# A hybrid decoder block: attention's filler jobs spread by VectorE share, start-up loads reordered, and the projection matmuls of the last stage moved one tile later

## The edit

- attend: `weave` is replaced by `spread`. All score chunks of a tile are one body, all other jobs (the selected branch's maxima, the next tile's preparation and window maxima) one filler list in a new order, and filler is placed so that its summed weight, from a table of VectorE shares, keeps step with the chunks; an "Xm" that a chunk group needs is pulled ahead of it.
- The merge weights' load and the store of zeros leave split_keys and are issued in attend after the third q tile's load.
- merge: ScalarE's queue issues the conv taps before x, and the two router loads after the taps have been copied.
- combine: Q of a tile is computed one step later, between the next tile's transposes and its G; the copy of p's transposes comes after the gate's sigmoid.

```diff
@@ split_keys
-        @block.sync
-        def _(sp):
-            load_merge_weights(sp, K, 0)
-            sp.wait_ge(s_z, 1)
-            sp.dma_start(K.y_d[NE * P:, :].rearrange("(b p) n -> p b n", p=P),
-                         K.zero_row[:, :].unsqueeze(1).to_broadcast([P, MAX_BLK - NE, D])).then_inc(K.s_zero, 16)
@@ attention_order
-def weave(a, b):
-    out, n = [], 0
-    for k, x in enumerate(a):
+VECTOR_SHARE = {"M": 7, "C": 8, "low": 10, "norm": 13, "cv": 8, "blocks": 70, "fin": 3}
+
+def spread(body, filler):
+    def share(x):
+        return VECTOR_SHARE.get(x[0], 1)
+    whole = sum(map(share, filler))
+    out, n, done = [], 0, 0
+    for k, x in enumerate(body):
+        if x[0] == "S" and x == score_jobs(*x[1:4])[0]:
+            need = ("Xm",) + x[1:4]
+            while need in filler[n:]:
+                out.append(filler[n])
+                done += share(filler[n])
+                n += 1
         out.append(x)
-        upto = (k + 1) * len(b) // len(a)
-        out += b[n:upto]
-        n = upto
-    return out
+        while n < len(filler) and done * (len(body) - 1) < (k + 1) * whole:
+            out.append(filler[n])
+            done += share(filler[n])
+            n += 1
+    return out + filler[n:]
...
-        seq += weave(score_jobs(t, 0, 0) + score_jobs(t, 0, 1), max_jobs(t, 1, 0))
-        seq += [("fin", t, 1, 0), ("last", t, 0, 0), ("Xm", t, 1, 0), ("last", t, 0, 1)]
-        seq += weave(score_jobs(t, 1, 0), max_jobs(t, 1, 1) + (first(t + 1) if more else []))
-        seq += [("fin", t, 1, 1), ("Xm", t, 1, 1), ("last", t, 1, 0)]
-        seq += weave(score_jobs(t, 1, 1), second(t + 1) if more else [])
-        seq += [("last", t, 1, 1)]
+        body = []
+        for br in range(2):
+            for g in range(NKV):
+                body += score_jobs(t, br, g) + [("last", t, br, g)]
+        filler = []
+        rows = largest(t, 1, 0)
+        if more:
+            filler += rows[:2] + first(t + 1) + rows[2:] + probs(t + 1)
+        else:
+            filler += rows
+        filler += [("Xm", t, 1, 0)] + largest(t, 1, 1)
+        if more:
+            filler += [("blocks", t + 1)]
+        filler += [("Xm", t, 1, 1)]
+        if more:
+            filler += window(t + 1)
+        seq += spread(body, filler)
@@ attention_order, placing
+            while st[0] == "cv" and ("Xo", st[1] - 2) in [x[1] for x in later]:
+                out.append(later.pop(0)[1])
             out.append(st)
@@ attend, SyncE
                 sp.dma_start(qrow[t % 2][:, :, :].rearrange("p h n -> p (h n)"), K.q_d[tile_at(t)]).then_inc(s_q[t % 2], 16)
+                if t == 2:
+                    load_merge_weights(sp, K, 0)
+                    sp.dma_start(K.y_d[NE * P:, :].rearrange("(b p) n -> p b n", p=P),
+                                 K.zero_row[:, :].unsqueeze(1).to_broadcast([P, MAX_BLK - NE, D])).then_inc(K.s_zero, 16)
@@ merge, ScalarE
-            act.dma_start(xt[:, :], x_view[0]).then_inc(s_xl, 16)
             act.dma_start(h2[0:CW, 0:CONV], K.conv_w[0]).then_inc(s_cl, 16)
             act.dma_start(h2[0:NCH, CONV:CONV + P], K.conv_b[0].rearrange("(c p) -> c p", p=P)).then_inc(s_cl, 16)
+            act.dma_start(xt[:, :], x_view[0]).then_inc(s_xl, 16)
             act.dma_start(wa[:, :, :], K.w_attn_out[0].rearrange("(k p) n -> p k n", p=P)).then_inc(s_wa, 16)
             act.dma_start(wc[:, :, :], K.w_conv_out[0].rearrange("(k p) n -> p k n", p=P)).then_inc(s_wc, 16)
             act.dma_start(wo[:, :, :], K.w_out[0].rearrange("(k p) n -> p k n", p=P)).then_inc(s_wo, 16)
+            act.wait_ge(s_ct, 1)
+            nc.scalar.copy(cwT[:, :, :], T[0][:, :, 0:CW])
+            nc.scalar.copy(cbT[:, :], T[0][:, 0, 64:64 + NCH]).then_inc(s_cte, 1)
             act.dma_start(wr[:, :, 0:NG], K.w_router_group[0].rearrange("(k p) n -> p k n", p=P)).then_inc(s_wo, 16)
             act.dma_start(wr[:, :, NG:NL], K.w_router_expert[0].rearrange("(k p) n -> p k n", p=P))\
                 .then_inc(s_wo, 16)
-            act.wait_ge(s_ct, 1)
-            nc.scalar.copy(cwT[:, :, :], T[0][:, :, 0:CW])
-            nc.scalar.copy(cbT[:, :], T[0][:, 0, 64:64 + NCH]).then_inc(s_cte, 1)
@@ combine, ScalarE
-                    act.wait_ge(s_t, 3 * j + 1)
-                    nc.scalar.copy(pT[:, :, :], TP[:, 0:KP, :]).then_inc(s_hT, 1)
...
                     nc.scalar.activation(gt[:, :], gt[:, :], ACT.Sigmoid).then_inc(s_gs, 1)
+                if now:
+                    if last:
+                        act.wait_ge(s_q, 2 * j)
+                    nc.scalar.copy(pT[:, :, :], TP[:, 0:KP, :]).then_inc(s_hT, 1)
@@ combine, TensorE
-                pe.wait_ge(s_hT, 3 * j + 1)
-                wait_if(pe, s_gm, 2 * j)
-                for b in range(2):
-                    for k in range(KP):
-                        lastt = nc.tensor.matmul(Q[b][:, :], pT[:, k, :], wp[:, k, ts(b, 512)],
-                                                 start=(k == 0), stop=(k == KP - 1))
-                    lastt.then_inc(s_q, 1)
-                pe.wait_ge(s_hT, 3 * j + 3)
...
+                if last:
+                    pe.wait_ge(s_hT, 3 * j)
+                    pe.wait_ge(s_gm, 2 * j)
+                    for b in range(2):
+                        for k in range(KP):
+                            lastt = nc.tensor.matmul(Q[b][:, :], pT[:, k, :], wp[:, k, ts(b, 512)],
+                                                     start=(k == 0), stop=(k == KP - 1))
+                        lastt.then_inc(s_q, 1)
+                if now:
+                    pe.wait_ge(s_hT, 3 * j + 2)
+                    if last:
+                        pe.wait_ge(s_ga, 2 * j)
...
@@ combine, VectorE
                     for b in range(2):
+                        dve.wait_ge(s_q, 2 * (j - 1) + b + 1)
                         nc.vector.tensor_tensor(gt[:, ts(b, 512)], Q[b][:, :], gt[:, ts(b, 512)],
                                                 ALU.mult).then_inc(s_gm, 1)
```

More of the change, by code:

```diff
@@ L601, in split_keys @@
         S = Sems(nc, ctx, "s")
-        s_b, s_a, s_z = S("high"), S("done"), S("zeroed")
+        s_b, s_a = S("high"), S("done")
         block = ctx.enter_context(nc.Block())
@@ L611, in _ @@
                 nc.scalar.copy(K.keyA[0:HD, g, :], K.keyB[0:HD, g, :].bitcast(F32))
-        @block.sync
-        def _(sp):
-            load_merge_weights(sp, K, 0)
-            sp.wait_ge(s_z, 1)
-            sp.dma_start(K.y_d[NE * P:, :].rearrange("(b p) n -> p b n", p=P),
-                         K.zero_row[:, :].unsqueeze(1).to_broadcast([P, MAX_BLK - NE, D])).then_inc(K.s_zero, 16)
         @block.vector
         def _(dve):
-            nc.vector.memset(K.zero_row[:, :], 0.0).then_inc(s_z, 1)
+            nc.vector.memset(K.zero_row[:, :], 0.0)
             for g in range(NKV):
@@ L678, in first, with probs, largest, window @@
         return [("Q", t, 0), ("low", t, 0), ("Q", t, 1), ("low", t, 1), ("C", t, 0), ("C", t, 1)]
[L680 to L684, removed]
+    def probs(t):
+        return [("norm", t, 0), ("norm", t, 1), ("Xc", t, 0), ("Xc", t, 1), ("cv", t)]
+    def largest(t, br, g):
+        return max_jobs(t, br, g) + [("fin", t, br, g)]
+    def window(t):
+        return ([("Xb", t)] + largest(t, 0, 0) + largest(t, 0, 1) + [("Xm", t, 0, 0), ("Xm", t, 0, 1)])
+    seq = first(0) + probs(0) + [("blocks", 0)] + window(0)
     for t in range(NT):
         more = t + 1 < NT
-        seq += weave(score_jobs(t, 0, 0) + score_jobs(t, 0, 1), max_jobs(t, 1, 0))
-        seq += [("fin", t, 1, 0), ("last", t, 0, 0), ("Xm", t, 1, 0), ("last", t, 0, 1)]
-        seq += weave(score_jobs(t, 1, 0), max_jobs(t, 1, 1) + (first(t + 1) if more else []))
-        seq += [("fin", t, 1, 1), ("Xm", t, 1, 1), ("last", t, 1, 0)]
-        seq += weave(score_jobs(t, 1, 1), second(t + 1) if more else [])
-        seq += [("last", t, 1, 1)]
+        body = []
[15 more added lines that the diff above has]
+        seq += spread(body, filler)
     out, pend, later = [], [], []
@@ L1905, in step @@
             def step(j, now, last):
-                if not now:
-                    return
-                pe.wait_ge(s_ld, 32 * j + 32)
-                for k in range(KP):
[L1910 to L1915, removed]
-                    lastt.then_inc(s_t, 1)
@@ L1917, in step @@
-                if isinstance(j, int) and j == 0:
-                    pe.wait_ge(K.s_wpl, 32)
-                pe.wait_ge(s_hT, 3 * j + 1)
-                wait_if(pe, s_gm, 2 * j)
-                for b in range(2):
-                    for k in range(KP):
-                        lastt = nc.tensor.matmul(Q[b][:, :], pT[:, k, :], wp[:, k, ts(b, 512)],
-                                                 start=(k == 0), stop=(k == KP - 1))
-                    lastt.then_inc(s_q, 1)
-                pe.wait_ge(s_hT, 3 * j + 3)
@@ L1927, in step @@
[L1927 to L1931, removed]
+                if now:
+                    pe.wait_ge(s_ld, 32 * j + 32)
```

(32 more changed lines are left out.)

## What the kernel has to compute

```python
h = rmsnorm(x);  z = h @ W_in                      # q, six K/V groups, gates, conv input, merge gates
attn = g0*compressed(q) + g1*selected(q) + g2*window(q)   # 8 heads of 64, 2 K/V groups, ALiBi, QK-norm
y_a = attn @ w_attn_out
y_c = silu(layernorm(depthwise_conv31(glu(z)))) @ w_conv_out
x = x + (sigmoid(gA) * y_a + sigmoid(gC) * y_c) @ w_out
x = x + hier_moe(rmsnorm(x))                       # top-1 of 4 groups, then 2 of 8 experts
gate = sigmoid(rmsnorm(x) @ w_ple_gate + b_ple_gate)
x = x + gate * (p @ w_ple_proj)                    # the last stage, "combine"
```

## Where the time went without the edit

| what | us |
|---|---|
| time, median of 3 | 4472.98 (4471.73 to 4474.85) |
| the profiled execution: its time, its span | 4475.32, 4473.7 |
| busy: TensorE matmul, VectorE, ScalarE, GpSimd | 3937.9, 1666.0, 944.5, 450.5 |
| stretch 930 to 1780 (attention): TensorE, VectorE, ScalarE busy of 850; granted clock | 760.44, 442.31, 372.30; 0.95 |
| stretch 1780 to 1900 (merge starts): TensorE, VectorE busy of 120; granted clock | 46.63, 65.94; 0.66 |
| merge start, ScalarE's queue: issue of the two router loads (L1235, L1236) | 14.87, 15.47 |
| merge start: copy of the conv taps (L1239) begins; the layer norm's sigmoid (L1249) begins | 1822.71; 1869.58 |
| stretch 4150 to 4475 (combine): TensorE, VectorE, ScalarE busy of 325; granted clock | 262.67, 104.49, 74.38; 0.91 |
| combine, one tile: transposes of p begin (L1910); the next tile's h3 is written (L1952) | 4266.16; 4285.05 |

### One profiled run, no edit

The page is one execution under the profiler, slowest core; times in us unless marked ns, Lnnn a source line. Parts: engine busy times, 40 slices in busy tenths (PEclk is TensorE's granted clock), DMA queues, the critical chain, the costliest instruction groups (busy, mean ns, idle before and its releaser), DMA issues. The chain is left out here.

```text
span 4473.7 us, 38101 instructions
## 1 busy us (share of the span) xinstructions
PE 3937.9 (88%) x12454; PEld 2008.5 (45%) x12455; DVE 1666.0 (37%) x4251; ACT 944.5 (21%) x1824; POOL 450.5 (10%) x596
## 2 busy tenths in 40 slices
PE   6999984999998887489999999769999999997887
PEld 3555572555554544134444444434444444443333
DVE  1111102555555554576677766530000000002332
ACT  1111102444444444001011101101111111111222
POOL 1111141121212211000000000000000000001110
PEclk9999955999999998699999999879999999998999
DMA  3111124000000000401101111248555476473221
GB/s 130 54 42 52 38 44 195 5 8 8 8 8 8 10 10 17 149 30 48 48 31 42 47 48 34 78 168 317 210 212 203 147 259 253 157 274 135 92 85 69
DMA packets 178890, 421.90 MB, mean 94 GB/s; under 512 B 11733, under 2 KB 40409, under 8 KB 178808
## 3 DMA queue, kind: packets, MB, share of 16 engines
q1 hardware_dynamic: 145808, 311.96, 20.1%
q10 hardware_dynamic: 20200, 62.61, 3.6%
q0 software_dynamic: 12800, 46.27, 3.0%
HBM read 332.81 MB, written 88.01 MB: 94 GB/s over the span
## 5 line engine op out<-in xcount | busy, mean ns | idle before, releaser
L1406 DVE SCALAR_TENSOR_TENSOR d_conv_acc<-d_conv_in,d_conv_tapsT,d_conv_acc 128x128 f32<-128x128 f32 x2040 | 541.0, 345 | 0.0
L465 PE MATMUL a_Z<-w_proj,a_hT 128*128 128x512 f32 (+1 forms) x1280 | 506.2, 556 | 0.7 <-ACT a_hT L342 0.7
L1309 PE MATMUL d_G<-w_merge,d_hT 128*128 128x512 f32 x1024 | 449.7, 597 | 25.9 <-ACT d_conv_biasT L1240 25.9
L1752 PE MATMUL e_Y<-w_down,e_hT 128*128 128x512 f32 x752 | 333.9, 597 | 33.9 <-issue 33.9
L465 PEld LDWEIGHTS a_Z<-w_proj,a_hT 128*128 128x128 f32 x1280 | 242.7, 191 | 253.5 <-issue 238.4
L1734 PE MATMUL e_G<-w_gate,e_xT 128*128 128x512 f32 x752 | 333.4, 596 | 0.9 <-DVE e_xT L1783 0.9
L1738 PE MATMUL e_U<-w_up,e_xT 128*128 128x512 f32 x752 | 330.4, 592 | 0.0
L1015 ACT ACTIVATE b_pT_ring<-b_X 128x512 f32<-128x512 f32 x412 | 245.9, 597 | 361.3 <-PE b_X L937 275.3
L1309 PEld LDWEIGHTS d_G<-w_merge,d_hT 128*128 128x128 f32 x1024 | 194.0, 192 | 259.1 <-issue 233.1
L952 PE MATMUL b_O<-b_pT_ring,vsel 128*65 128x512 f32 x544 | 293.6, 632 | 1.0 <-ACT b_pT_ring L1015 1.0
L1787 DVE TENSOR_TENSOR e_h_rows<-e_U,e_silu 128x512 f32<-128x512 f32 x47 | 32.5, 692 | 620.3 <-PE e_U L1738 620.3
(11 more groups left out here) (352 smaller groups left out, 4667.7 us busy)
## 6 DMA issues: line engine op xcount, KB each, us to landing
w_gate<-in_w_exp_gate SPq DMA_DIRECT2D x32, 2048.0 KB, 11.4
w_up<-in_w_exp_up SPq DMA_DIRECT2D x32, 2048.0 KB, 16.4
w_down<-in_w_exp_down SPq DMA_DIRECT2D x32, 2048.0 KB, 22.0
y_d<-e_y_rows ACTq DMA_DIRECT2D x47, 512.0 KB, 9.0
y_d<-zero_row SPq DMA_DIRECT2D x1, 16384.0 KB, 52.1
w_proj<-in_w_in SPq DMA_DIRECT2D x4, 2048.0 KB, 14.8
a_x_rows<-in_x SPq DMA_DIRECT2D x16, 512.0 KB
hT_d<-a_hT SPq DMA_DIRECT2D x16, 512.0 KB, 2.6
```

The source lines that it names most:

```text
L465: last = nc.tensor.matmul(Z[n][:, 0:m], hT[:, k, :], w[:, k, o:o + m], start=(k == 0), stop=(k == KD - 1))
L1309: last = nc.tensor.matmul(G[b][:, :], hT[:, k, :], K.wm[half][:, k, ts(b, HALF)], start=(k == 0), stop=(k == KD - 1))
L1406: ins = nc.vector.scalar_tensor_tensor(acc[:, k, :], src, cwT[:, k, t:t + 1], acc[:, k, :], ALU.mult, ALU.add)
L1752: last = nc.tensor.matmul(Y[b][:, :], hT[:, k, :], wd[par][:, k, ts(b, 512)], start=(k == 0), stop=(k == KF - 1))
```

## Timing with the edit

Change in run time: -3.6%.

The changed kernel takes 4312.73 us (4308.98 to 4313.72) against 4473.56 us beside it: a ratio of 0.9639, with a 95% interval of 0.9623 to 0.9656, about 161 us less. It is faster, and inside the forecast's range of 4255 to 4345.

The account below looks back on a forecast made before the run. TensorE was taken to bound every stage touched, so its waits counted: 53 (attention's start) + 22 (merge's start) + 78 (combine) + 25 (inside attention) = 178 us gained, so 4295 us, range 4255 to 4345.

Parts of the forecast that it names:

- four terms: Gains forecast at attention's start, merge's start, combine and inside attention: 53 + 22 + 78 + 25 = 178 us.
- Combine: Combine: without TensorE's 4.4 us wait and the slow Q matmuls, 5.2 us by 15 tiles, 78 us gained.
- new period: Combine: a tile's period falls from 24.64 us to about 19.2, given a loop of 18.9 us.
- Attention's start: Attention's first q tile: TensorE's 56.0 us wait behind 4 MB load and 16 MB store shrinks to some 3; 53 us gained.
- the 20 MB: Attention: the 4 MB load and 16 MB store run under TensorE-bound work; only the fourth q tile queues behind them.
- Merge's start: Merge's first convolution: the 25.9 us wait for copied taps goes and the shift should pass through; 22 us gained.
- the limit of every stage: Whole kernel: TensorE bounds every stage touched, so what counts is where it waits.
- late weights: Merge's start: the shift should pass through unless the 12 MB of other weights are then late.
- Inside attention: Attention: an even spread removes a third of some 80 us of waits; 25 us gained, the least certain term.
- The strongest rival that the forecast named: Attention: TensorE stalls on four-bank ring or late block choice, 15 us in each of 16 tiles; 4510 us; slower 0.02.

## Review

### Why the total was right, and three of its four terms were too large

**The main cause is combine's order.** It made the kernel 95.5 us shorter between combine's first transpose and the end of the span, of 162.5 us in all, and put alone into the kernel before it took it to 4379.15 us, 93.7 us less. TensorE used to compute a tile's projection Q before its gate product G, and had to wait 4.4 us in each tile until VectorE had read the last tile's Q. Two things are paid for: the wait, 66.3 us in 15 times, and a TensorE clock at half its rate (a granted clock of 0.50) for most of the matmuls behind it, so that eight matmuls took 5.14 to 6.67 us, 86.2 us in 15 tiles, where they take 3.60 (54.0) without the wait. The two add up to 98.5 us; some 3 us of new idle come off. With G simply computed before Q in the same tile, so that the wait is covered without any lag, the kernel took 4390.55 us, which shows that the wait is what cost, and that the lag of one tile only adds the last 0.7 us a tile.

**Combine: right in mechanism, too small in size.** The forecast took both the wait and the slow matmuls, and said 78 us; 95.5 were measured. It had the old period of a tile from the one that lasted 24.64 us, and its subtraction is off: 24.64 less 19.2 is 5.44, not 5.2, so its own numbers give 82 us. Slow groups of matmuls lasted anything from 5.14 to 6.67 us, and the mean period behind the first tile was 25.02 us ((4440.97 - 4090.68) / 14). Its new period, 19.2 us, was set by a loop of 18.9 us with a margin on top; 18.67 were measured ((4283.44 - 4022.10) / 14). That loop, from a tile's output rows to the next tile's normed rows, does hold the tiles now: in nine of them TensorE waits 0.15 to 0.42 us for the normed rows. And the forecast left out the ends: the first tile gained 1.5 us, and the last 5.0 (27.76 us from its first transpose to the end of the span, before it was 32.73). 14 times 6.35 and these two make 95.4.

**Attention's start: the step that failed is reading one idle row as one wait.** The forecast took TensorE's 56.0 us of idle ahead of the first q tile, less 3, as gained: 53 us. The idle began at 681.9 us, in the stage before, while ScalarE was still splitting keys; attention's queues started at 691.35 us, so only 46.5 us of it were the load's. And a second wait lay beneath it: TensorE waits for GpSimd's four clears of 0.95 us each, which end at 695.5 us. The first matmul came at 695.52, 42.4 us earlier. With the loads moved alone the kernel took 4434.85 us, 34 to 49 us less. The forecast's claim that the 20 MB are free under attention held: attention lasted 1044.50 us in that run against 1042.45, and two runs with the same attention differ by more (2.9 us).

**Merge's start: the step that failed is that the 25.9 us would pass through to the convolution.** TensorE waited these 25.9 us for the copied convolution taps, while ScalarE issued the two router loads. 22 us were forecast and 11.6 measured up to the first convolution. The forecast had TensorE as the limit of every stage; in the first 120 us of merge VectorE was the busier engine (65.94 us against 46.63), and what holds its convolution decides. The taps were indeed ready 32 us earlier, counted from attention's last matmul (1735.1 less 1724.3 us, before it was 1823.0 less 1780.3). But VectorE begins only when seven constants have landed as well, and in the changed kernel's trace its wait was ended by the last of them:

```profile
1755.50 1.12 DVE L1429 TENSOR_SCALAR d_conv_acc<-d_conv_in,d_conv_tapsT,d_conv_biasT 128x128 f32<-128x128 f32 x4 [32.34 <-DMA d_b_router<-in_b_router_expert]
```

That last constant, 16 KB, was issued at 1734.83 us and landed 20.6 us later, with the 16 DMA engines full:

```profile
1745.00:1756.00 11.00, 10.01 (x24) 4.16 (x22) 0.50 (x2) 0.00 (x0) 0.00 (x0) 1.00 1.04 399
```

The forecast named late weights as the risk, but what came late were the small constants, issued just ahead of some of those weights and beside the others. The Trainium skill's page "DMA: Bandwidth & Descriptors" (section "Issuing engines are not separate DMA queues") says that transfers started by different engines run on the same 16 DMA engines and interleave. By that rule ScalarE's weights can slow SyncE's constants, and the trace agrees: 399 GB/s in all, and 20.6 us for 16 KB. With VectorE's wait for the constants moved behind the first convolution, the convolution started at 1735.71 us and the kernel took 4300.32 us, which shows that they held it. Of the 19.8 us by which it started earlier, 12.4 were kept: the second convolution waited 5.96 us for its input.

**Inside attention: right in sign, with the new order's own wait left out.** 25 us were forecast, a third of what was put at some 80 us of idle in attention, and 13.7 measured; with the old order put back, the changed kernel took 4328.61 us, 15.9 us more. The idle between attention's first and last matmul was 105.3 us and fell to 86.6, while the matmuls got no shorter (937.12 us busy, then 942.13). The spread did remove waits that the forecast named: that for the minus-maxima fell from 24.2 to 7.6 us. But it also puts the transposes of the probabilities right behind VectorE's normalisation, and TensorE waits there 31.0 us in 19 times and runs at half clock for some 10 us behind five of the longer waits. With these transposes some jobs later the kernel took 4275.54 us and attention 989.24, 53 us less than the 1042.45 before: 32 us of idle and 21 us of matmul time. So one placement in the new list kept three quarters of this from the changed kernel, and the forecast's term for attention was idle alone, with nothing for the clock.

**The strongest rival that the forecast named, a stall of 15 us in every tile on the ring of four banks or on a late block choice, did not come.** The longest wait for a block choice was 5.4 us, once. The new stall that did come was another, for the normalised probabilities, at 31.0 us in all.

The four terms were 53, 22, 78 and 25 us and came out as 42.4, 11.6, 95.5 and 13.7. That the total of 178 comes so near to 161 is luck: the error of one term hid those of the others.

### What to carry to other kernels

Read an idle row's start as well as its length: what of it lies in the stage before, and which second wait stands beneath the first (a clear, a constant, an input of the next step), is what bounds the gain. TensorE paid twice for its wait of 4.42 us in 15 tiles, with 66.3 us of idle and with 32.2 us in slower matmuls behind it. Such a wait is worth covering with any independent product, even without a lag or another buffer: computing G ahead of Q gave 82 of the 94 us. When a job list is spread anew, look first at pairs of jobs where one engine's result is consumed by the very next job of another.

### What the runs showed of the hardware

- The lost clock can cost nearly as much as the idle in front of it: in attention, with the transposes of the probabilities some jobs later, their wait was 28.2 us shorter (31.0 to 2.8), and the same 4136 matmuls were busy 26.3 us less. With G ahead of Q, idle of 0.81 us in each tile of combine left the next 32 matmuls at 13.99 us against 13.90; behind idle of 3.31 and 4.42 us the granted clock was at 0.50, and behind one wait of 2.52 us in attention at 1.00.
- Issuing a load can itself take long when much is outstanding. Before the change the issue of the first q tile, behind the 20 MB, held SyncE's queue for 32.23 us. After it the first two together took 0.81 us, and the fourth, which now comes behind the 20 MB, 9.49 us:

```profile
691.35 32.23 SPq L802 DMA_DIRECT2D b_q_tile<-q_d  x1
```

```profile
691.50 0.81 SPq L824 DMA_DIRECT2D b_q_tile<-q_d  x2
...
733.67 9.49 SPq L824 DMA_DIRECT2D b_q_tile<-q_d  x1
```

- Two small router loads of merge, 16 and 128 KB, held ScalarE's queue for 14.35 and 14.80 us after the change, as much as before (14.87 and 15.47). They were not made faster, only put where ScalarE had nothing to do; its next work began at 1801.83 us. Whether their many short runs or the full DMA engines made their issue slow was not tried.
